# Moving the casts of the sample's states on ScalarE, and the state additions and a PSUM bank on VectorE and TensorE

### What is the reference?

```python
# gated linear attention, in chunks; S is the state of a head (64 x 128)
q_in = qc * jnp.exp(cum);  k_in = kc * jnp.exp(-cum)
att = jnp.where(mask, q_in @ k_in.T, 0.0)
o = att @ vc + q_in @ S                                  # S: here the casts of the states are read
S = jnp.exp(last)[..., None] * S + k_out.T @ vc          # the state update
...
o = rmsnorm(o, gla_norm_g) * jax.nn.silu(r)
yc = bg * conv3(cg * hin)
x = x + g1 * (jnp.concatenate([o, yc], axis=-1) @ w_out)
```

### What was edited?

Three edits of the lists. ScalarE casts the states in stage 9, behind its eviction of H of tile 9, and no longer at the end of stage 8. In stage 10 VectorE makes additions 4 and 5 ahead of `og` and `r`, and additions 7 and 6, in this order, ahead of `yc`. State update 6 goes into PSUM bank 0 (shared with gz, gu and mod), where it had bank 5; the others alternate between banks 5 and 1 as before.

```diff
@@ bank_uses
         elif what == "kvs":
-            use((what, i), (5, 1)[i % 2])
+            use((what, i), 0 if i == 6 else (5, 1)[i % 2])
@@ act_order (ScalarE)
                 yield "gz", k
                 yield "H", k
+                if k == SPOS:
+                    yield "sg_cast", 0
...
-                if k == SPOS - 1:
-                    yield "sg_cast", 0
                 if k + 2 <= NT:
                     yield "sq", k + 2
@@ dve_order (VectorE)
                 yield "T", (k + 1 if k < LAST else NT + 1)
+                if k == SPOS + 1:
+                    yield "kve", 4
+                    yield "kve", 5
                 if k != NB:
                     yield "og", k - 1
                 yield "r", k
                 if k == SPOS + 1:
-                    yield "kve", 4
-                    yield "kve", 5
+                    yield "kve", 7
+                    yield "kve", 6
                 yield "yc", k
                 if end is not None:
                     yield "out", end
-                if k == SPOS + 1:
-                    yield "kve", 6
-                    yield "kve", 7
```

### What does the profiler show before the change?

How to read it: one execution, slowest core, us unless ns; L and a number is a source line. 1 busy time by engine, 2 the same in 40 slices (tenths; PEclk the granted TensorE clock), 3 DMA queues, 4 the chain that set the end, 5 groups by cost and what they waited for, 6 DMA issues and landing times.

```text
span 863.7 us, 18792 instructions; the slowest of 8 cores (858.4 to 863.7 us)
## 1 busy us (share of the span) xinstructions
PE 804.2 (93%) x6862; PEld 542.9 (63%) x6862; DVE 373.5 (43%) x707; ACT 313.3 (36%) x803; POOL 237.3 (27%) x265
## 2 busy tenths in 40 slices
PE   0379999998989999999999999999999999999996
PEld 0324566676767677775666666666666666666663
DVE  0214755564564556652334353342632524325232
ACT  2245454356465445633223232232322322223121
POOL 2300336665675566632020020010200202002020
PEclk9999999999999999999999999999999999999999
DMA  8999713867233785499933031030130200301001
GB/s 181 165 182 169 134 54 88 183 208 132 79 89 111 172 171 125 139 167 181 183 87 110 1 64 60 13 106 6 38 86 13 98 14 13 110 13 50 1 34 41
DMA packets 31136, 83.53 MB, mean 97 GB/s; under 512 B 16052, under 2 KB 16836, under 8 KB 26312
## 3 DMA queue, kind: packets, MB, share of 16 engines
q0 software_dynamic: 5616, 39.36, 27.0%
q1 hardware_dynamic: 25432, 42.98, 16.3%
HBM read 96.58 MB, written 20.12 MB: 135 GB/s over the span
## 4 chain that ended last, share of the span: by engine, by line
PE 88%; DMA 5%; ACT 2%; DVE 2%; issue 1%; SPq 0%; POOL 0%; POOLq 0%; DVEq 0%; ACTq 0%
PE pb L563 56%; PE pb L767 27%; DMA wmix<-w_in_vg 2%; DMA wg_sb<-w_gate_up 2%; PE pb L651 1%; PE pb L609 1%; DMA h2T<-xp 1%; PE pb L592 0%; PE pb L674 0%; ACT wpre L886 0%; DVE h2T L1281 0%; PE pb L720 0%; DVE hT L1281 0%; ACT late L1002 0%; PE pb L702 0%
## 5 line engine op out<-in xcount | busy, mean ns | idle before, releaser
L563 PE MATMUL pb<-h2T,wmix 128*128 128x256 bf16 (+3 forms) x1288 | 157.5, 280 | 7.9 <-DMA wmix<-w_in_vg 7.9
L1692 POOL TENSOR_TENSOR xr<-xr,tmpG 128x512 f32<-128x512 f32 x33 | 40.8, 1268 | 391.0 <-DVE tmpG L1440 391.0
L563 PEld LDWEIGHTS pb<-h2T,wmix 128*128 128x128 bf16 (+1 forms) x1288 | 120.6, 98 | 43.7 <-issue 10.8
L563 PE MATMUL pb<-h2T,wpre 128*128 128x256 bf16 (+1 forms) x1152 | 124.7, 267 | 0.1
L1043 ACT ACTIVATE er<-pb 128x512 f32<-128x512 f32 x68 | 40.7, 598 | 220.3 <-PE pb L563 220.3
L563 PEld LDWEIGHTS pb<-h2T,wpre 128*128 128x128 bf16 x1152 | 107.5, 98 | 18.8 <-issue 0.2
L563 PE MATMUL pb<-hT,wmix 128*128 128x128 bf16 (+1 forms) x1768 | 108.3, 220 | 2.3 <-ACT G_s L882 1.3
L563 PEld LDWEIGHTS pb<-hT,wmix 128*128 128x128 bf16 (+1 forms) x1768 | 100.9, 98 | 7.0 <-issue 4.2
L1043 ACT ACTIVATE u_p<-pb 128x512 f32<-128x512 f32 x68 | 40.6, 598 | 83.3 <-PE pb L563 83.3
L1636 POOL TENSOR_TENSOR xr<-xr,tmpG 128x512 f32<-128x512 f32 x30 | 37.8, 1265 | 71.8 <-DVE tmpG L1354 71.8
L1430 DVE SCALAR_TENSOR_TENSOR hT<-pb,er 128x512 bf16<-128x512 f32 x28 | 19.3, 689 | 85.0 <-ACT er L1043 85.0
(11 more groups left out here) (213 smaller groups left out, 1147.8 us busy)
## 6 DMA issues: line engine op xcount, KB each, us to landing
wpre<-w_ada POOLq DMA_DIRECT2D x12, 1024.0 KB, 15.7
xr<-x_spill SPq DMA_DIRECT2D x17, 512.0 KB, 4.0
x_spill<-xr SPq DMA_DIRECT2D x15, 512.0 KB, 4.1
yp<-xr SPq DMA_DIRECT2D x15, 512.0 KB, 2.7
xr<-xp SPq DMA_DIRECT2D x11, 512.0 KB, 4.7
wpre<-w_up POOLq DMA_DIRECT2D x4, 1024.0 KB, 10.1
wmix<-w_up POOLq DMA_DIRECT2D x4, 1024.0 KB, 21.9
wmix<-w_down POOLq DMA_DIRECT2D x4, 1024.0 KB, 24.0
```

Source lines behind the costliest of these rows:

```text
L563: m = pe.matmul(out, lhsT=lhsT(kc), rhs=rhs(kc), start=(kc == 0), stop=(kc == nk - 1))
L1692: pool.tensor_tensor(out=x[:, half * 512:(half + 1) * 512], in0=x[:, half * 512:(half + 1) * 512], in1=tmpG[:, half * 512:(half + 1) * 512 ...
```

### How fast was the old version?

| | |
|---|---|
| time, median of 3 runs | 865.07 us (865.0 to 866.14) |
| profiled execution: its time, its span | 865.24 us, 863.7 us |
| spans of the eight cores | 858.4 to 863.7 us |
| mean granted TensorE clock of the cores | 0.993 to 0.995 |
| busy: TensorE, VectorE, ScalarE, GpSimd | 804.2, 373.5, 313.3, 237.3 us |
| chain that ended last | PE 88%, DMA 5%, ACT 2%, DVE 2%, issue 1% |

### What was predicted before the run?

TensorE was taken to bound the kernel. Gains of 4.7 us (3.0 + 1.7) from the casts and 3.2 us (2.7 + 0.5) from the state updates sum to 7.9 us, giving 857.2 us, range 855.5 to 860.0.

### Faster or slower?

The edit saved 0.89% of the run time.

The changed kernel took 857.29 us (median of 4 runs, 856.92 to 857.87), against 865.04 us of the kernel before in the same comparison: ratio 0.9911, 95% interval 0.9894 to 0.9928, a gain of 7.7 us.

A forecast was written before the change was run, and what follows sets the result against it.

The forecast's parts named there:

- The casts held up an eviction that TensorE waited for: Output projection of tile 7: moving ScalarE's 3.88 us of casts removes a 3.0 us wait and 1.7 us of slow matmuls.
- The clock's term: Output projection of tile 7: its sixteen matmuls took 5.30 us instead of 3.62 after the idle stretch; gain 1.7 us.
- The casts' new place: Behind the sample's H: casts fall where ScalarE was idle during the projection; kT of tile 8 is wanted only microseconds later.
- State updates: Last two state updates and qk: waits of 1.4 and 0.7 us and 1.1 us of slow qk go; gain 2.7 us net.
- new waits: State updates: about 0.3 us for bank 1 and about 0.2 us for bank 0 before the next gz, 0.5 in all.
- the clock's recovery: Behind qk, the q and k projection: perhaps 0.5 us more gained as the granted clock recovers.
- Order and bank: State updates: additions 4 and 5 two VectorE operations earlier and update 6 in a free bank, together gaining 2.7 us.
- The rival: Casts ahead of kT and the gate delay scan and state product; idle stretch only changes place: 866.5 us, chance slower 0.03.

### Why was the prediction right?

The forecast was 857.2 us, the measurement 857.29. The cause is the removal of two waits of TensorE, which bounds the kernel there: of the 8.4 us between the spans of the slowest cores of the two profiles, 4.2 us were gained where the output projection of tile 7 had waited for ScalarE (called stage 9 here: the stretch from the gate matmuls of stage 8, L651, to those of stage 9) and 3.4 us where the sample's states are updated (stage 10: from the gate of stage 10 to that of stage 11), each with the granted clock's fall behind the wait. The other 0.8 us lie ahead of stage 9, in work that the change does not touch.

- **The casts held up an eviction that TensorE waited for.** In front of ScalarE's eviction of the transposed attention outputs they kept the output projection waiting. The forecast: 3.0 us of idle time and 1.7 us of slow matmuls behind it, 4.7 in all. Shown: with the casts alone moved the kernel took 858.75 us against 863.21 on the same chip, and stage 9 fell to 18.0 to 18.1 us on every core, from 21.1 to 24.05. Between the slowest cores of the two profiles it gave 4.20 us, from 22.87 to 18.67: the later one lost about 0.6 us against the 18.05 of the others by a pause in the q and k projection, which the profile puts down to nothing and which the old wait would have taken in.
- **The clock's term was right for the core that was read, not for all.** The 1.7 us was the price on core 5. Three cores paid nothing behind the same wait, four paid 1.7 and one 2.9. Core 5 set the time, but not through this term alone: core 7 lost as much in the two stages (53.6 us together on either) and ended 5.2 us earlier, as it had come to stage 9 that much sooner. That the forecast taken from core 5's rows came within 0.1 us of the time is luck as much as reading; the prediction did not look at other cores. The die medians of the two profiles fell by 6.1 and 5.6 us, the time by 7.7; in a repeat on another chip the median core fell by 7.5 and the time by 8.2.
- **The casts' new place is free.** The forecast put them into the time of the output projection. They delay the next item, the eviction of the transposed keys, by about 0.7 us, and TensorE waits for nothing behind it.
- **State updates.** The last two updates waited for PSUM banks that VectorE emptied late, and the q and k projection for the last of them. The forecast: 1.4 + 0.7 + 1.1 of waits and slow clock gone, 0.5 of new waits, 0.5 more from the clock's recovery, 3.2 in all. Measured: 3.43 us on the slowest cores, 3.4 us with this part alone. Of the new waits the one for bank 1 came out at 0.40 us, for 0.3 forecast; the one of 0.2 us for bank 0 did not appear, addition 6 being done in time. The clock was worth 1.6 us on six cores (30.8 against 29.17 us) and nothing on two.
- **Order and bank.** The prediction took them together, and rightly so. With the new order of the additions but update 6 back in bank 5 the q and k projection waited 1.26 us for that bank; with update 6 in bank 0 but the old order update 7 waited 1.59 us for bank 1. Each alone saved 0.6 to 0.7 us of a stage of 29.17, both saved 1.9.
- **The rival did not come about.** It held that the casts in front of the gate would only move the idle stretch. The stage behind has 18.05 us before and after, and from the gate of stage 11 to the end it is 593.7 us in both: the shift reaches the end whole.

The clock's part is seen in the rows: with about 3 us idle before it, the same projection took 3.6, 5.3 or 6.5 us on different cores. The longest took 6.49 us for what takes 3.62 at full speed, at a granted clock of 0.55, so nearly all of it ran at 1.2 GHz. By the Trainium skill, "TensorE: Matmul & The Clock Gate", Part 1, the gate knows two levels, 1.2 and 2.4 GHz, and how many matmuls run at the lower one differs from run to run for the same kernel. The trace agrees with the first as far as 6.49 against 3.62 us, a ratio of 1.79, stays below two; the second it shows only from core to core, where one execution has three different lengths.

### What carries over to other kernels?

A long piece of work on an engine with slack (here 3.9 us on ScalarE, busy 36%) costs the bottleneck as soon as it stands in front of something short that the bottleneck waits for; look for a place where the bottleneck has work of that length in hand, and move it there. Where a chain of results passes through two or three PSUM banks, list for each the addition that frees it: taking away one of two waits in a row lets the other grow, and either edit alone saved 0.6 to 0.7 us where both saved 1.9. And price a wait on TensorE at its length plus what the granted clock takes behind it, read on all cores, and see which core ends last and why: here the core on which the clock took most (2.9 us) was not the one that set the time.

### What did the runs show of the hardware?

The same wait does not always bring the granted clock down. In one execution of the kernel before, 2.6 to 3.1 us of idle time slowed the following matmuls on five of eight cores; with the state updates alone changed, 2.1 to 3.0 us did so on six. The length does not sort them: a core with 3.10 us kept its speed, and one with 2.08 us, behind a shorter pause of 0.7 us, lost it. The waits of stage 10 (0.8, 1.4 and 0.7 us between short pieces of work) brought the clock down on six of eight, but on only one of eight when stage 9 ran without a wait. A wait of 1.0 us in front of the output projection, or of 1.3 or 1.6 us among the state updates, each tried once, left the stage's length equal within 0.1 us on all eight cores of the profiled executions. Why one core is struck and another not, the runs don't tell.
